# A hybrid decoder layer on eight cores: token sums split into high and low parts by token block, the recurrence's gate products in quarters, one attention projection ahead of a weight unit

## What was changed

The sums over x are taken token block by token block into four banks, each as three fp32r products; ScalarE makes the high part of x and of the scores, VectorE the low part. A unit's low part now overwrites the unit in its page, so the four low pages become weight pages, and the pages of x come free block by block. The recurrence's gate products use only the two nonzero 64x64 quarters of each 128x128 matrix, four matmuls per step; the input gate's halves come out exchanged, and ScalarE writes them back in order by two activations. The attention's q is projected ahead of the RG input's last unit, and the levels and gate products move up or down by one tile. Key scores move behind the fifth gate tile. The page planner takes times in us instead of steps.

```diff
-PLAN = ([("full", 5, range(4)), ("full", 0, range(1)), ("own", 4, range(4)), ("full", 0, range(1, 4)),
-         ("own", 1, range(4)), ("own", 7, range(4))]
+PLAN = ([("full", 5, range(4)), ("full", 0, range(1)), ("own", 4, range(4)), ("full", 0, range(1, 3)),
+         ("own", 1, range(4)), ("full", 0, range(3, 4)), ("own", 7, range(4))]
...
-PG_HHI, PG_HLO, PG_WHI, PG_WLO = 0, 4, 8, 12
+PG_HHI, PG_HLO, PG_WHI = 0, 4, 8
...
-OPEN = ([(p, -1, _LAST, None) for p in range(35, N_PAGES)]
+OPEN = ([(p, -1, _LAST, None) for p in (*range(12, 16), *range(35, N_PAGES))]
...
-        + [(p, STEP[U_I], _LAST, "xtok") for p in range(20, 24)]
+        + [(p, STEP[U_I] - SUMS + SUMS / 4 * (p - 19), _LAST, ("xtok", p - 20)) for p in range(20, 24)]
...
-                elif event == "xtok":
-                    sp.wait_ge(gsum_done, 4)
+                elif event is not None and event[0] == "xtok":
+                    sp.wait_ge(gsum_done, event[1] + 1)
...
+            def x_high(b):
+                act.wait_ge(unit_used, FULL_UNITS[4 + b] + 1)
+                mark(a_.activation(whi[:, b], xtok[:, b], ACT.Copy), hi_act)
...
-                for g, (dst, bias) in enumerate(((rg_a, half_b[:, j:j + 1]), (rg_u, half_b[:, 4 + j:5 + j]))):
-                    act.wait_ge(rg_gate, 2 * j + g + 1)
-                    mark(a_.activation(dst[:, j], pacc[:, (2 * j + g) % 4], ACT.Tanh, scale=0.5, bias=bias), rg_sig)
+                act.wait_ge(rg_gate, j + 1)
+                mark(a_.activation(rg_a[:, j], pacc[:, (2 * j) % 4], ACT.Tanh, scale=0.5, bias=half_b[:, j:j + 1]), rg_sig)
+                for r in range(2):
+                    rows, other = slice(OWN * r, OWN * r + OWN), slice(OWN * (1 - r), OWN * (2 - r))
+                    mark(a_.activation(rg_u[other, j], pacc[rows, (2 * j + 1) % 4], ACT.Tanh, scale=0.5,
+                                       bias=half_b[rows, 4 + j:5 + j]), rg_sig)
...
+            for part in range(2):                      # ScalarE, after the scores; VectorE makes sc_lo of it
+                pair = HALVES[part]
+                act.wait_ge(sc_dve, 1)
+                act.wait_ge(sc_act, 1)
+                mark(a_.activation(sc_hi[:, pair], sc[:, pair], ACT.Copy), sc_act)
...
+            def x_low(b):
+                dve.wait_ge(hi_act, X_SPLIT + b + 1)
+                mark(v.tensor_tensor(low_at[PG_XTOK + b][:], xtok[:, b], whi[:, b].bitcast(F32), ALU.subtract), lo_dve)
...
-                for g in range(2):
-                    if j >= 2:
-                        pe.wait_ge(rg_sig, 2 * j + g - 3)
-                    mm(pacc[:, (2 * j + g) % 4], rgw[:, g, j], rg_xc[:, j], start=True, stop=True).then_inc(rg_gate, 1)
+                if j >= 2:
+                    pe.wait_ge(rg_sig, 3 * (j - 1))
+                for g, r in ((0, 0), (1, 1), (0, 1), (1, 0)):
+                    rows = slice(OWN * r, OWN * r + OWN)
+                    to = OWN * (r if g == 0 else 1 - r)
+                    last = mm(pacc[to:to + OWN, (2 * j + g) % 4], rgw[rows, g, j, rows], rg_xc[rows, j],
+                              start=True, stop=True)
+                last.then_inc(rg_gate, 1)
...
-            def score_sums(i):
-                bank = (pc, pside)[i % 2]
...
-                for dt in range(2):
-                    for b in range(4):
-                        k = 2 * i + dt
-                        last = mm(bank[:, 256 * dt:256 * dt + 256], xtok[:, b, k * P:(k + 1) * P], sc[:, b],
-                                  start=(dt == 0 and b == 0), stop=(b == 3), skip_group_check=True)
+            def score_sums(b):
+                pe.wait_ge(lo_dve, X_SPLIT + b + 1)
+                if b == 0:
+                    pe.wait_ge(rg_sig, 12)
+                    pe.wait_ge(sc_dve, 2)
+                elif b == 2:
+                    pe.wait_ge(sc_dve, 3)
+                x_hi, x_lo = whi[:, b], low_at[PG_XTOK + b]
+                for k in range(KT):
+                    c = slice(k * P, (k + 1) * P)
+                    dst = pacc[:, k // 2, 256 * (k % 2):256 * (k % 2) + 256]
+                    mm(dst, x_hi[:, c], sc_hi[:, b], start=(b == 0 and k % 2 == 0), stop=False, skip_group_check=True)
+                    mm(dst, x_hi[:, c], sc_lo[:, b], start=False, stop=False, skip_group_check=True)
+                    last = mm(dst, x_lo[:, c], sc_hi[:, b], start=False, stop=(b == 3), skip_group_check=True)
+                    if b == 3 and k % 2 and k < KT - 1:
+                        last.then_inc(bank_done, 1)
                 last.then_inc(gsum_done, 1)
...
             own_tile(0, U_HQ)
-            full_unit(1, 1, lambda: turn_q(0))
-            full_unit(1, 2)
+            full_unit(1, 1)
+            full_unit(1, 2, lambda: turn_q(0))
+            own_tile(1, U_SQ)
             level(0)
             full_unit(1, 3)
             level(1)
-            own_tile(1, U_SQ)
-            level(2)
             pe.wait_ge(own_copied, 1)
             own_tile(0, U_G, lambda: turn_q(1))
+            level(2)
+            pe.wait_ge(own_copied, 2)
+            gate_tile(0, 1)
             level(3)
-            pe.wait_ge(own_copied, 2)
-            gate_tile(0, 1, lambda: rg_products(0))
+            gate_tile(1, 1, lambda: rg_products(0))
             level(4)
-            gate_tile(1, 1, lambda: rg_products(1))
+            pe.wait_ge(g_ready, 1)
+            gate_tile(2, 0, lambda: rg_products(1))
             level(5)
-            pe.wait_ge(g_ready, 1)
-            gate_tile(2, 0, lambda: rg_products(2))
+            gate_tile(3, 0, lambda: rg_products(2))
             level(6)
-            gate_tile(3, 0, lambda: rg_products(3))
+            pe.wait_ge(gate_ready, 1)
+            gate_tile(4, 1, lambda: rg_products(3))
             key_scores()
-            pe.wait_ge(gate_ready, 1)
-            gate_tile(4, 1)
             gate_tile(5, 1)
```

More of the change, by code:

```diff
@@ L43 @@
 W_RG, W_SQ, W_SK, W_SV, W_HQ, W_F, W_I, W_G = range(8)
+PACE = {"full": 5.7, "own": 1.1, "gate": 1.3, "val": 0.9, "br": 1.0, "out": 1.2, "up": 0.95, "dn": 0.9}
+SUMS = 10.5
 UNITS = {}
@@ L52 @@
         FULL_UNITS += range(_first, _first + len(_units))
-    _start = (STEP[-1] if STEP else 0) + (18 if _kind == "val" else 0)
-    STEP += [_start + (_u + 1) * (6 if _kind == "full" else 1) for _u in range(len(_units))]
+    _start = (STEP[-1] if STEP else 9.0) + (SUMS if _kind == "val" else 0)
+    STEP += [_start + (_u + 1) * PACE[_kind] for _u in range(len(_units))]
 NU = len(STEP)
-FULL_INDEX = {_u: _i for _i, _u in enumerate(FULL_UNITS)}
+SPLIT_INDEX = {_u: _i + (4 if _i >= 8 else 0) for _i, _u in enumerate(FULL_UNITS)}
+X_SPLIT = 8
 U_K, U_V = (UNITS["full", w] for w in (W_SK, W_SV))
@@ L75 @@
 _LAST = STEP[-1] + 1
-OPEN = ([(p, -1, _LAST, None) for p in range(35, N_PAGES)]
+OPEN = ([(p, -1, _LAST, None) for p in (*range(12, 16), *range(35, N_PAGES))]
         + [(p, -1, STEP[FULL_UNITS[7]], None) for p in (28, 29)] + [(p, -1, STEP[U_GATE[0] + 3], None) for p in range(30, 34)]
-        + [(PG_HGB, STEP[U_SQ], STEP[U_K + 3], "b")]
+        + [(PG_HGB, STEP[U_G], STEP[U_K + 3], "b")]
         + [(p, STEP[U_GATE[0]], STEP[U_K + 3], "kd") for p in (26, 27)]
         + [(PG_RGW, STEP[U_GATE[4]], _LAST, "rgw")]
-        + [(p, STEP[U_I], _LAST, "xtok") for p in range(20, 24)]
+        + [(p, STEP[U_I] - SUMS + SUMS / 4 * (p - 19), _LAST, ("xtok", p - 20)) for p in range(20, 24)]
         + [(p, STEP[U_K + 1], _LAST, "ya") for p in (16, 17, 28, 29, 30, 31, 32, 33)]
-        + [(4 * i + u, STEP[U_V + u], _LAST, ("v", u)) for u in range(4) for i in range(4)]
+        + [(4 * i + u, STEP[U_V + u], _LAST, ("v", u)) for u in range(4) for i in range(3)]
         + [(p, STEP[U_BR[2]], _LAST, "av") for p in (26, 27)])
[L87 to L93, removed]
 def landing_places():
@@ L99, in landing_places @@
     uses, places = {}, []
+    asked = 2.0
     for U in range(NU):
-        place = min((f for f in free if gone(U) <= f[2]), key=lambda f: (f[0], f[1]))
-        _, page, _, event, before = place
-        place[0], place[3], place[4] = gone(U), None, U
+        fits = [f for f in free if STEP[U] <= f[2]]
+        in_time = [f for f in fits if f[0] <= asked]
+        place = (min(in_time, key=lambda f: (f[2], f[0], f[1])) if in_time
+                 else min(fits, key=lambda f: (f[0], f[1])))
+        first, page, _, event, before = place
+        asked = max(asked, first) + (1.6 if U != 3 else 6.0)
+        place[0], place[3], place[4] = STEP[U], None, U
         uses[page] = uses.get(page, 0) + 1
@@ L136, in raw_tile, with low_tile @@
             return at(PLACES[U][0], 1024)
+        def low_tile(U):
+            return low_at[PLACES[U][0]][:]
         hhi, hlo = rounded("hhi", PG_HHI, [P, KT, S]), rounded("hlo", PG_HLO, [P, KT, S])
-        whi, wlo = rounded("whi", PG_WHI, [P, RING, 1024]), rounded("wlo", PG_WLO, [P, RING, 1024])
+        whi = rounded("whi", PG_WHI, [P, RING, 1024])
+        low_at = {page: rounded(f"low{page}", page, [P, 1024])
```

(86 more changed lines are left out.)

## The program it belongs to

```python
h = rms_norm(x, ln_gains[0])                     # x: 512 tokens x 1024
rg_x, sb_q, sb_k, sb_v, hg_q, hg_f, hg_i, hg_g, gate_a, gate_b, gate_c = split(h @ w_in)
y_a = rg_lru(conv(rg_x), w_a, b_a, w_x, b_x, lam)  # r, i = sigmoid(x_block @ w + b): 8 blocks of 64x64
y_b = stick_breaking_attention(sb_q, sb_k, sb_v)
y_c = hgrn2_branch(hg_q, hg_f, hg_i, hg_g, ...)    # scores(q, f) @ value, with value = h @ w_i
x = x + rms_norm(sum(sigmoid(gate_b) * (y_b @ w_branch[b])) @ w_out)
x = x + rms_norm(relu(rms_norm(x) @ w_up) ** 2 @ w_down)
```

## Where the time went without the edit

| | |
|---|---|
| median of 3 runs | 271.09 us (270.69 to 271.29) |
| the profiled execution's own time | 270.76 us |
| its span, slowest core (6) | 269.1 us |
| spans of the eight cores | 263.8 to 269.1 us |
| granted TensorE clock, mean | 0.98 to 1.00 of full speed |
| TensorE matmul busy | 250.6 us (93%) |
| VectorE, ScalarE busy | 108.6 us, 103.0 us |
| HBM read | 79.20 MB, 295 GB/s over the span |
| the weight queue's share of 16 DMA engines | 89.4% |

### Its profile

One profiled execution on the slowest core, in us unless ns is written; L12 is line 12 of the kernel. 1 busy time (PEld: TensorE's weight loads), 2 busy tenths in 40 slices (PEclk: granted clock), 3 DMA queues, 4 the chain that ended last, 5 costly groups with the idle time before them and its releaser, 6 DMA issues.

```text
span 269.1 us, 4354 instructions; the slowest of 8 cores (263.8 to 269.1 us)
## 1 busy us (share of the span) xinstructions
PE 250.6 (93%) x1496; PEld 166.8 (62%) x1496; DVE 108.6 (40%) x173; ACT 103.0 (38%) x161; POOL 16.4 (6%) x47
## 2 busy tenths in 40 slices
PE   5399999698999999999999999999978999999983
PEld 5278876577654446689888888865543332466642
DVE  0458355997969532289522516401423000000002
ACT  1469569981440507980421167171012111100001
POOL 3003710012010000000000000000000000000000
PEclk9779999999999999999999999999999999999997
DMA  5999998993599999971999999999999999999961
GB/s 71 296 318 339 345 353 284 356 321 138 197 276 317 339 340 331 358 269 32 311 304 334 343 331 348 335 296 322 325 360 331 351 314 307 327 350 342 335 269 41
DMA packets 22773, 79.75 MB, mean 296 GB/s; under 512 B 2784, under 2 KB 3040, under 8 KB 22752
## 3 DMA queue, kind: packets, MB, share of 16 engines
q1 hardware_dynamic: 22608, 79.45, 89.4%
q10 hardware_dynamic: 144, 0.02, 0.1%
HBM read 79.20 MB, written 0.26 MB: 295 GB/s over the span
## 4 chain that ended last, share of the span: by engine, by line
PE 64%; SPq 12%; DMA 9%; ACT 6%; issue 3%; DVE 3%; POOL 1%; DVEq 0%; ACTq 0%; POOLq 0%
SPq L306 12%; PE pown L1088 11%; PE pacc L1046 7%; DMA arena<-in_wu 6%; PE pacc L1047 6%; PE pacc L1048 6%; PE pacc L1185 3%; DMA par<-in_par 3%; PE pown L1061 3%; PE pc L1227 3%; PE pacc L1088 3%; PE pside L1227 3%; PE pacc L1108 2%; PE pown L1108 2%; PE pown L1048 1%
## 5 line engine op out<-in xcount | busy, mean ns | idle before, releaser
L1046 PE MATMUL pacc<-hhi,whi 128*128 128x512 f32 x96 | 39.6, 412 | 4.9 <-DVE wlo L706 4.6
L1047 PE MATMUL pacc<-hlo,whi 128*128 128x512 f32 x96 | 38.6, 402 | 0.0
L1048 PE MATMUL pacc<-hhi,wlo 128*128 128x512 f32 x96 | 38.4, 400 | 0.0
L1088 PE MATMUL pown<-arena 128*64 128x512 f32 x128 | 28.6, 596 | 0.3 <-ACT arena L656 0.3
L1108 PE MATMUL pacc<-arena 128*64 128x256 f32 x160 | 24.2, 381 | 0.9 <-DMA arena<-in_wu 0.8
L1046 PEld LDWEIGHTS pacc<-hhi,whi 128*128 128x128 f32 x96 | 18.7, 195 | 9.9 <-issue 6.1
L695 DVE TENSOR_TENSOR wlo<-arena,whi 128x1024 fp32r<-128x1024 f32 x15 | 18.2, 1218 | 16.3 <-ACT whi L434 16.3
L1088 PE MATMUL pown<-arena,hown 128*64 128x512 f32 x96 | 23.4, 600 | 0.0
L1007 DVE TENSOR_TENSOR arena<-pacc,gains 128x256 f32<-128x256 f32 x1 | 0.4, 423 | 55.7 <-ACT arena L650 55.7
L434 ACT ACTIVATE whi<-arena 128x1024 fp32r<-128x1024 f32 x15 | 15.6, 1054 | 17.0 <-PE pacc L1048 14.2
L1048 PEld LDWEIGHTS pacc<-hhi,wlo 128*128 128x128 f32 x96 | 18.7, 195 | 4.2
(11 more groups left out here) (269 smaller groups left out, 368.1 us busy)
## 6 DMA issues: line engine op xcount, KB each, us to landing
arena<-in_wu SPq DMA_DIRECT2D x139, 512.0 KB, 15.6
arena<-in_xs SPq DMA_DIRECT2D x4, 512.0 KB, 15.9
arena<-in_xt SPq DMA_DIRECT2D x3, 512.0 KB, 11.1
arena<-in_xt SPq DMA_DIRECT2D x2, 256.0 KB, 7.5
arena<-in_wu SPq DMA_DIRECT2D x2, 256.0 KB, 7.7
arena<-in_rgw SPq DMA_DIRECT2D x1, 512.0 KB, 16.9
gains<-in_gains SPq DMA_DIRECT2D x1, 512.0 KB, 17.1
x_tok<-in_xo SPq DMA_DIRECT2D x1, 256.0 KB, 16.4
```

The lines of the kernel that those rows point to most:

```text
L1046: mm(bank, left[0], right[0], start=(k == 0), stop=False)
L1047: mm(bank, left[0], right[1], start=False, stop=False)
L1048: last = mm(bank, left[1], right[0], start=False, stop=(k == KT - 1))
L1088: last = mm(bank[OWN * half:OWN * half + OWN], tile, raw_tile(U)[:, 512 * half:512 * half + 512], start=(k == 0), stop=(k == n_k - 1))
```

## Timing with the edit

Run time went down by 3.3%.

The changed kernel took 262.07 us (median of 4, 261.48 to 262.59); the kernel before took 270.92 us beside it. The ratio is 0.967, with a 95% interval of 0.965 to 0.970: 8.9 us less. The spans of the eight cores were 263.8 to 269.1 us before and 255.7 to 260.5 us after. Executions in which cores of one die had a clearly lower granted clock than the rest (0.80 to 0.95) are left out of all times and ratios; the fifth experiment has no others, so it is read on its six cores at 0.98 to 1.00.

What follows compares the result with a forecast made beforehand. TensorE and the weight queue were taken to bound the end together. TensorE's cuts of 2.5 to 3, 3.8 and 2.0 us, less 1 us of waits, were summed to 7.5 to 8; the queue allowed 6.5 to 7: 264.2 us (260.8 to 268.2).

Steps and rivals of the forecast that it cites:

- Gate products in quarters: Recurrence's gate products on TensorE: four quarters run together, a step 0.9 to 1.0 us instead of 1.9, gaining 3.8 us.
- The wait for the copy of q: TensorE's wait of 2.0 us for the copy of q goes, because the turn comes one unit later.
- The sums over x in three cheaper products: Sums over x on TensorE: about 14 us become 11 to 11.5 us as 96 fp32r products, 2.5 to 3 us less.
- New waits: TensorE loses perhaps 1 us, as the value tile waits for VectorE's reads of the last banks.
- The queue allows about 6.5 to 7 us: Weight queue: nearly all 6.4 us lost behind 120 us returns, pages free about 13 us earlier; slightly less than TensorE's gain.
- A change gains only if it moves both: TensorE and the weight queue bound the end together, so moving only one gains nothing.
- The way to the slower side: Ten more splitting operations ahead of the recurrence, quarters one after another, late splits and pages: 272.5 us; chance of slower 0.08.

Runs made afterwards that it cites:

- the fifth experiment: Kernel before with only the new order and the quarters, old page plan and f32 sums; no whole time to compare, first own projection to MLP 155.9 us.
- second execution: The changed kernel run once more with nothing changed, as reference; 263.62 us, ratio 0.964 to the kernel before.

## Looking back

### Why the prediction was right, and which of its sizes were off

The main cause: TensorE's own path became shorter. From the first own projection to the MLP it went from 160.1 to 152.6 us, 7.5 us of the 8.9 us measured, and the three cuts that were forecast are the ones that made it: by the runs with one of them put back, the gate products in quarters 3.6 us, the attention projection moved ahead 3.3 us, the split sums 1.1 us net, 8.0 us if they are added. The forecast was 264.2 us (260.8 to 268.2); measured were 262.07 us. For TensorE alone it gave 7.5 to 8 us (its terms add up to 7.3 to 7.8), and 7.5 us came; that is in part luck, as a gain 1.3 us larger in one term made up for smaller gains in others.

- **Gate products in quarters, forecast 3.8 us:** right. With full products put back that stretch took 3.6 us more, and the time was 266.7 us. A step took 1.02 us in place of 1.91. The Trainium skill, TensorEngine Tiling (Array Packing), section Key Properties, says that tiles operate independently and can load and multiply in parallel; by that rule, the trace agrees, with four 512-column quarters that start within 0.02 us of each other and take 1.02 us, where one full product takes 0.96 us. The Trainium skill, TensorEngine Tiling (Array Packing), section Restrictions and Gotchas, says that different row tiles cannot use one PSUM bank at the same time; here quarters from both row halves wrote one bank, in different partitions, and still took 1.02 us for the four, so here the measurement decides.
- **The wait for the copy of q, forecast to go and give 2.0 us:** right in kind, too small. The new order was worth 3.3 us. It removed a second wait, 0.8 us for GpSimd's first level, since an own projection now runs while GpSimd finishes; the prediction had passed over it. Both came back, 2.1 and 0.8 us, when the order alone was put back; the remaining 0.4 us stay open.
- **The sums over x in three cheaper products, forecast 2.5 to 3 us:** too large. They took 12.1 us in place of 14.0, 1.9 us less, or 2.2 us less without the wait of 0.3 us behind them, which belongs to the next point. The lower end of the spacing, 0.11 us, didn't come: starts are 0.12 us apart. A 512-column product starts every 0.23 us, so the time beyond the columns does not halve with them.
- **New waits, forecast 1 us:** right in size, 1.2 us, half right in place. Only 0.3 us were at the value tile; 0.9 us were at the turn of the HGRN2 output. With the sums in f32 again, without the splits, both vanished, and TensorE's path was 1.1 us longer: that is the net worth of the split sums.
- **The queue allows about 6.5 to 7 us: this step failed.** The prediction took the lower of two bounds, TensorE's and the queue's, and 264.2 us is built on it. It counted only the queue's stop behind 120 us (share 0.36, 6.4 us lost). The queue had a second one from 55 to 70 us (share 0.52, 7.2 us lost), and that went as well. Either the new order or the new page plan is enough for it: the kernel before with only the new order and the quarters, which come later, ran at share 1.00 there, and the changed kernel with the old order at 0.98. The first of x's pages came free some 17 us earlier, and not 13 us, counted from the first own projection. In the changed kernel the last weights landed near 250 us and TensorE ended at 256 us, so the queue did not hold it back; in a second execution three of the eight cores waited 0.5 to 2.5 us for the last weights, so the room is small.
- **"A change gains only if it moves both" held one way only.** With TensorE's program unchanged, but four pages empty and x's pages freed after the last sum, TensorE's path up to the MLP stayed at 152.7 us and the stretch behind it grew by 6.0 us, to a time of 268.4 us; TensorE waited 4.2 us for weights on the slowest core. The other way round, with the old page plan and only the new order and the quarters, that path fell by 4.2 us, and the longest span among the six cores with a granted clock of 0.98 to 1.00 was 3.0 us less than in the kernel before: most of it arrived without a page being added, as the queue's stop from 55 us had gone with the new order. Whether all 7.5 us would have is open: it wasn't tried.
- **The way to the slower side,** quarters one after another and late splits, did not occur: the quarters ran together, and the splits, twelve operations and not ten, made TensorE wait 1.2 us.

### What to carry to other kernels

Where an engine and a queue are both near full, list every stop of the queue before taking one as its limit: here the one left out was as large as the one counted (7.2 and 6.4 us), and it went with a new order under the old page plan as well as with a new page plan under the old order. A block-diagonal product pays for its zeros in whole passes; cut into quarters that lie apart in the array, it gave back 3.6 of 7.7 us here, while three cheaper products in place of one f32 product gave back 1.9 of 14.0 us. Bring an engine forward, and the readers that it had outrun with ease become its waits: with f32 sums behind the same order, two banks in turn cost 1.9 us of waiting and four cost none; with the split sums four cost 0.3 us.

### What the runs showed of the hardware

- Four 64x64 quarters, two writing each bank, ran together: 1.02 us for four 512-column f32 products, where one full 128x128 product takes 0.96 us.
- fp32r products of 256 columns with a full 128x128 load start every 0.12 us, and of 512 columns every 0.23 us; three of the former stand against one f32 product of 256 columns in 0.43 us (two starts 0.22 us apart), so the split saves about a sixth here, not more.
- Behind 190 us TensorE ran in part at the 1.2 GHz level on six of the eight cores of the changed kernel (granted clock 0.58 to 0.96 in stretches of 5 us), just after it had been idle for up to 2.4 us of 5 between the output product and the MLP. From the MLP's first product to TensorE's last, the end stretch, it took 60.6 to 62.2 us on those six, and 59.7 us on each of the two cores that stayed at 2.4 GHz. Both sorts had about the same idle time (2.4 us from 190 to 195 us on core 7; 1.4 and 1.1 us from 185 to 195 us on core 6), so idle time alone doesn't tell the two apart. Stretches of core 7, with the fall, and of core 6, without:

```profile
190.00:195.00 5.00, 2.60 (x12) 1.45 (x12) 3.56 (x9) 1.73 (x6) 0.00 (x0) 0.74 1.01 327
195.00:200.00 5.00, 5.00 (x16) 1.48 (x12) 0.00 (x0) 0.00 (x0) 0.00 (x0) 0.58 1.01 341
```

```profile
185.00:190.00 5.00, 3.63 (x34) 2.25 (x30) 1.67 (x5) 1.21 (x5) 0.00 (x0) 1.00 0.99 338
190.00:195.00 5.00, 3.93 (x20) 1.67 (x20) 1.97 (x4) 1.11 (x3) 0.00 (x0) 1.00 1.02 339
```

- So the end stretch of a single core mixes two things. It took 59.7 us wherever the clock stayed full and no weights were late, in the kernel before (core 7) as in the changed one. With no late weights the 1.2 GHz level added up to 2.5 us. At full clock, late weights added up to 3.8 us in the second execution of the changed kernel (63.4 us on core 2), more than the 2.5 us that TensorE is seen to wait.
